# A one-layer diffusion backbone on eight cores: modulation vectors computed in pieces beside the input projection, and the retention stage's first loads issued during the end of attention

## The chip, the cores and the metric

The program runs on all 8 cores of one Trainium2 chip. Each core works on one sample of the batch (4096 latent tokens and 256 context tokens of width 1024) and no core talks to another. The metric is the device time of the slowest core in microseconds.

## The reference, cut to what matters

```python
sh1, sc1, g1, sh2, sc2, g2 = split(silu(c) @ w_ada + b_ada, 6)       # w_ada: 1024 x 6144
csh1, csc1, ...           = split(silu(c_ctx) @ w_ada + b_ada, 6)
hx = rmsnorm(x, norm1_g) * (1 + sc1) + sh1 ; hc = the same of ctx with csc1, csh1
xq xk xv xrq xrk xrv xrg xga xgb = split(hx @ w_in)                  # w_in: 1024 x 6656
o_na  = neighbourhood attention(xq, xk, xv; context keys; bias)
o_ret = bidirectional chunked retention(rope(xrq), rope(xrk), xrv), normalised, * silu(xrg)
merged = sigmoid(xga) * (o_na @ w_proj_na) + sigmoid(xgb) * (o_ret @ w_proj_ret)
x = x + g1 * (merged @ w_out)
hx2 = rmsnorm(x, norm2_g) * (1 + sc2) + sh2
x = x + g2 * conv_ffn(hx2)          # w_up, depthwise conv, silu(a) * val, w_down
y = rmsnorm(x, final_norm_g)
```

Only sh1, sc1 (columns 0 to 2047 of w_ada) are needed to begin. g1, sh2 and sc2 are used from the retention stage on, g2 in the last stage.

## The kernel before

Every engine runs one list of instructions, written out by hand, with semaphores between them (`w.wait_ge`). `Ev` counts are waited for at most once per value.

**Stage 0 (modulation).** SyncE loads `w_ada` in twelve chunks of 1024 x 512 f32 (2 MB each) into two buffers `wa`. TensorE multiplies each: eight chunks as columns (`L401`, 32 matmuls of 128x128 by 2 columns), four as rows for the gates g1, g2 (`L407`, 8 matmuls of 512 columns). GpSimd's queue meanwhile loads seven column blocks of `w_in` as bf16 (`w1`). VectorE adds the biases. The row results go to DRAM (`gbc`). `end0` makes every engine wait for all of it, the store to DRAM too.

**Stage 1 (projection and attention).** The work is cut into slots. `groups` is a list of 236 projection groups (NS = 236): 12 of the context tokens (n = 8) and 28 for each of 8 blocks of 512 tokens (4 k, 4 q, and v, rq, rk, r0, r1 for four tiles). In slot s TensorE does group s, one pair (128 queries by 128 keys) of attention, and what tables put there: the transposes of a token tile (`x_at`, L744), of rotated q and k (`q_at`), of an attention output (`o_at`), a state update of retention (`s_at`). Three banks of PSUM are handed round in the order of the list `ring`. Attention is S (L790, TensorE), T = S + bias (L888, VectorE, four buffers), P = exp(T) (L631, ScalarE), PV (L807, TensorE). VectorE multiplies by the rotary tables (L867), GpSimd adds them up (L959). `btab`, the bias table (4.35 MB), is loaded where stage 0's buffers were. After slot 235 the pairs of the last three query tiles are left: this stretch is called the tail. SyncE stores all results in the order of the slots.

**Stage 3 (retention output, gates, merging)** goes over 32 chunks, last first, with loads two chunks ahead (`sp3_ld`: K, qT, kT, V, sfi, hxi, oN). Weights come over GpSimd's queue: `wrg` in slot 218, `wg` and `wpn` in slot 236, `wpr` and `wo` after `end1`. `end1` makes each engine wait for every store of stage 1. Then `act3_tab` and `dve3_tab` make the decay tables from `c2`. **Stage 5** is the ConvFFN.

## Time and profile before

| | us |
|---|---|
| median of 3 runs | 2638.07 (2636.98 to 2696.29) |
| the profiled execution, its own time | 2641.26 |
| its span on the slowest core (core 3) | 2639.7 |
| spans of the 8 cores | 2624.5 to 2639.7 |
| TensorE busy | 2423.6 (92%) |
| VectorE, ScalarE, GpSimd busy | 1414.1, 1230.5, 960.3 |

The span is from the first to the last instruction of the core. The profiled execution lies 3.2 us above the median of the runs. Queue q1 ("hardware dynamic") carries what SyncE issues, q0 ("software dynamic") what GpSimd issues; both move their data on the same 16 DMA engines.

### The profile page before, as it was taken

The numbers are of one execution on the slowest core, as the hardware profiler recorded it, in microseconds if no ns is written. First come the engines' busy times: TensorE is split into PE (matmuls) and PEld (weight loads), VectorE is DVE, ScalarE is ACT, GpSimd is POOL, SyncE is SP. The second block draws the span as 40 slices with busy tenths as digits, with TensorE's granted clock in tenths as the row PEclk, the third lists the DMA queues.
The fourth block names the chain that finished last, engine by engine and source line by source line (L and its number), as shares of the span: only waits on it lengthen the run. The fifth ranks groups of instructions, "written<-read, shape, count | busy, mean of one in ns | idle before, by whom it ended". The sixth has DMA issues, their size and how long they took to land.

```text
span 2639.7 us, 48438 instructions; the slowest of 8 cores (2624.5 to 2639.7 us)
## 1 busy us (share of the span) xinstructions
PE 2423.6 (92%) x15268; PEld 1276.6 (48%) x15268; DVE 1414.1 (54%) x2840; ACT 1230.5 (47%) x1843; POOL 960.3 (36%) x1452
## 2 busy tenths in 40 slices
PE   5878999999998399999999998489999999999998
PEld 5754555555555155555555554244444444444443
DVE  0004677777776245555555554276777655444552
ACT  0013677777767245544444453255555434333331
POOL 1002222222222155555555554353444433333433
PEclk9868999999998599999999999699999999999999
DMA  9744343243337934434343344797325123331222
GB/s 220 197 150 165 111 115 109 77 117 97 95 89 127 191 103 120 119 114 119 112 118 112 109 120 92 138 149 131 62 53 114 63 86 102 102 102 58 86 70 81
DMA packets 330187, 296.81 MB, mean 112 GB/s; under 512 B 177874, under 2 KB 279122, under 8 KB 329556
## 3 DMA queue, kind: packets, MB, share of 16 engines
q1 hardware_dynamic: 286820, 257.56, 33.8%
q0 software_dynamic: 43120, 36.18, 10.0%
q8 instruction: 129, 2.11, 0.3%
q14 instruction: 118, 0.97, 0.1%
HBM read 231.55 MB, written 98.31 MB: 125 GB/s over the span
## 4 chain that ended last, share of the span: by engine, by line
PE 81%; DMA 8%; DVE 5%; ACT 2%; issue 2%; POOL 1%; SPq 0%; DVEq 0%; ACTq 0%; POOLq 0%
PE psum_all L1650 22%; PE psum_all L1153 13%; PE psum_all L1666 12%; PE psum_all L734 8%; PE psum_all L1222 4%; PE psum_all L1203 4%; PE psum_all L729 4%; PE psum_all L401 3%; DMA t_wa<-w_ada 3%; PE psum_all L790 2%; DMA t_h2b<-hx2T 2%; DVE t_hx L842 2%; PE psum_all L807 1%; DVE t_rtmp L867 1%; ACT t_mT L1406 1%
## 5 line engine op out<-in xcount | busy, mean ns | idle before, releaser
L1685 ACT ACTIVATE t_ct<-psum_all,sb_cst 128x512 f32<-128x512 f32 x352 | 272.2, 777 | 259.6 <-PE psum_all L1650 258.8
L1153 PE MATMUL psum_all<-t_w,t_hxi 128*128 128x512 bf16 x1536 | 354.6, 381 | 0.0
L1718 DVE SCALAR_TENSOR_TENSOR t_ct<-psum_all,sb_cst,t_ct 128x512 f32<-128x512 f32 x352 | 260.8, 747 | 145.2 <-ACT t_ct L1685 145.0
L1650 PE MATMUL psum_all<-t_h2b,t_w 128*128 128x512 bf16 x1408 | 309.2, 383 | 27.2 <-DMA t_h2b<-hx2T 27.2
L734 PE MATMUL psum_all<-t_w,t_hx 128*128 128x512 bf16 x1344 | 317.7, 381 | 11.7 <-DVE t_rtmp L867 11.6
L1650 PE MATMUL psum_all<-t_h2b,t4n_wu 128*128 128x512 bf16 x1408 | 305.0, 379 | 0.0
L1790 POOL TENSOR_TENSOR t_hT<-t_ct 128x512 bf16<-128x512 f32 (+1 forms) x176 | 192.0, 1091 | 296.4 <-ACT t_ct L1691 295.6
L1725 DVE SCALAR_TENSOR_TENSOR t_ct<-psum_all,sb_cst,t_ct 128x512 f32<-128x512 f32 x352 | 246.6, 742 | 0.0
L631 ACT ACTIVATE t_PT<-t_T 128x512 bf16<-128x512 f32 x312 | 187.9, 629 | 125.0 <-DVE t_T L888 121.5
L888 DVE TENSOR_TENSOR t_T<-psum_all,t_btab 128x512 f32<-128x512 f32 x308 | 197.7, 684 | 70.3 <-PE psum_all L790 69.5
L1650 PEld LDWEIGHTS psum_all<-t_h2b,t_w 128*128 128x128 bf16 x1408 | 138.8, 99 | 197.4 <-issue 34.6
L1153 PEld LDWEIGHTS psum_all<-t_w,t_hxi 128*128 128x128 bf16 x1536 | 149.6, 98 | 155.2 <-issue 2.5
L1650 PEld LDWEIGHTS psum_all<-t_h2b,t4n_wu 128*128 128x128 bf16 x1408 | 137.7, 98 | 166.2
L734 PEld LDWEIGHTS psum_all<-t_w,t_hx 128*128 128x128 bf16 x1344 | 119.6, 98 | 151.0 <-issue 16.6
L1391 ACT ACT_TABLE_LOAD x32 | 41.1, 1283 | 276.0 <-PE psum_all L1153 267.4
L1666 PE MATMUL psum_all<-t4n_wd,t_hT 128*128 128x512 bf16 (+1 forms) x726 | 167.5, 379 | 0.0
L1666 PE MATMUL psum_all<-t4n_wd,t_hTlo 128*128 128x512 bf16 (+1 forms) x726 | 167.5, 379 | 0.0
L1697 ACT ACTIVATE t_junk<-t_x 128x1024 bf16<-128x1024 f32 (+1 forms) x33 | 34.9, 1056 | 277.9 <-POOL t_x L1801 277.9
L1801 POOL TENSOR_TENSOR t_x<-t_tmp,t_x1b 128x512 f32<-128x512 f32 (+1 forms) x66 | 83.4, 1264 | 154.6 <-DVE t_tmp L1736 154.6
L1222 PE MATMUL psum_all<-t_wo,t_mT 128*128 128x512 bf16 x512 | 123.5, 385 | 16.6 <-ACT t_mT L1406 16.6
L401 PE MATMUL psum_all<-t_sc,t_wa 128*128 128x2 f32 x512 | 109.6, 352 | 31.2 <-DMA t_wa<-w_ada 31.2
L959 POOL TENSOR_TENSOR t_qkr<-t_rtmp 128x256 bf16<-128x256 f32 x64 | 46.5, 726 | 252.1 <-DVE t_rtmp L867 252.1
(151 smaller groups left out, 3752.5 us busy)
## 6 DMA issues: line engine op xcount, KB each, us to landing
t_xt<-x SPq DMA_DIRECT2D x64, 512.0 KB, 4.2
t_wa<-w_ada SPq DMA_DIRECT2D x12, 2048.0 KB, 11.6
x<-t_x SPq DMA_DIRECT2D x32, 512.0 KB, 2.9
t_h2b<-hx2T SPq DMA_DIRECT2D x16, 1024.0 KB, 11.3
t_x1b<-x SPq DMA_DIRECT2D x32, 512.0 KB, 5.5
y<-t_x SPq DMA_DIRECT2D x31, 512.0 KB, 2.9
...
```

What stands on the lines that cost most here:

```text
L401: i = w.e.matmul(pcol[:, j * 4 + cch, :], wt[:, ko, cch * 128:(cch + 1) * 128], sc[:, ko, :], start=(ko == 0), stop=(ko == 7))
L631: w.e.activation(PT_all[:, u % 4, :], src, AF.Exp).then_inc(S1["a_P"].sem, 1)
L734: i = w.e.matmul(pb[:, :], hx[:, ko, i_ * 128:(i_ + 1) * 128], w1[:, ko, c0:c0 + 512], start=(ko == 0), stop=(ko == 7))
L888: w.e.tensor_tensor(Tv, Sv, btab[:, e0:e0 + 2, g:8:2, :].rearrange("p e h q -> p h e q"), ALU.add).then_inc(S1["v_T"].sem, 1)
L1153: i = w.e.matmul(pb[:, :], hv[:, ko, :], wt[:, ko, c0:c0 + 512], start=(ko == 0), stop=(ko == 7))
L1222: i = w.e.matmul(pb[:, :], mT_all[:, j % 2, k * 128:(k + 1) * 128], wo[:, k, nh * 512:(nh + 1) * 512], start=(k == 0), stop=(k == 7))
L1650: i = w.e.matmul(banks[UP_BANKS[u % 6]][:, 0:FB], wu[:, k, part * 1408 + fp * 128:part * 1408 + (fp + 1) * 128], h2b_r[q % 2][:, k, :], st ...
L1666: i = w.e.matmul(banks[4 + nh][0:m, :], src, wd[:, fp, nh * 512:(nh + 1) * 512], start=(fp == 0), stop=(fp == 21))
L1685: w.e.activation(ct_all[:, F % 3, part, 2:FB + 2], banks[UP_BANKS[u % 6]][:, 0:FB], AF.Identity, scale=cw[:, fch, 0:1], bias=cbias[:, fch: ...
L1718: w.e.scalar_tensor_tensor(ct[:, 1:FB + 1], pu[:, 0:FB], cw[:, fch, 1:2], ct[:, 1:FB + 1], ALU.mult, ALU.add).then_inc(S5["v_c1"].sem, 1)
L1725: w.e.scalar_tensor_tensor(ct[:, 0:FB], pu[:, 0:FB], cw[:, fch, 2:3], ct[:, 0:FB], ALU.mult, ALU.add).then_inc(S5["v_c2"].sem, 1)
L1790: w.e.tensor_tensor(hT_all[:, q % 2, fp, 0:n], ct_all[:, F % 3, 0, 0:n], ct_all[:, F % 3, 1, 0:n], ALU.mult).then_inc(S5["g_h"].sem, 1)
```

## The change

1. **Stage 0** computes only the first four chunks of `w_ada` (sh1, sc1), in four buffers. The first two token tiles are loaded and normalised ahead of them. `end0` is gone. GpSimd issues the loads of `w1` only after the four chunks have landed, each block with a semaphore of its own, in the order k, v, rk, r0, r1, q, rq.
2. **The other 4096 columns** of `w_ada` are 16 vectors d of 256 columns, each loaded as 8 pieces of 128x256 f32, with a ninth piece of biases for the 8 vectors that are gates: 136 pieces. Piece i belongs to slot 14 + 8i/5. SyncE loads it three pieces ahead (`sp1_piece`), GpSimd multiplies it by silu(c) and adds it up (`pool1_mac`), and two slots after the eighth piece TensorE sums over partitions with a matmul by ones (`pe1_d`, a new item "d" of the ring) and VectorE adds the bias (`dve1_d`).
3. **Memory**: `regA` holds one hx buffer and the token tiles (two instead of three); it is laid out so that `wga` (half of the gate weights) lies on it and is loaded in slot 212. T has three buffers instead of four.
4. **The tail**: when SyncE reaches slot 241 it waits for all stores of stage 1 but oT (`end1_early`) and issues `c2`, the first two chunks' loads and `S` (`sp3_first`). The decay tables are made by ScalarE in slots 243 to 246 and VectorE in slots 244 to 247. In slot 236 GpSimd issues `wgb`, `wpn`, `wpr`; only `wo` waits for `end1`. oN has its own loads (`sp3_oN`) and semaphores.
5. Stage 3's order on TensorE begins with ga0, sc, ga1, st0, gb0, st1, gb1. The loads of `w_up` over `wpr` wait for `p_pr` 128.

```diff
     def sp0(w):
         w.e.dma_start(out=cst[:, :], in_=cst_d[:, :]).then_inc(S0["cst_ld"].sem, 16)
-        w.e.dma_start(out=badag[:, :], in_=badag_d[:, :]).then_inc(S0["badag_ld"].sem, 16)
-        for j in range(12):
-            w.wait_ge(S0["ada_pe"], j - 1)
...
+        sp1_x(w, 0)
+        sp1_x(w, 1)
+        for j in range(4):
+            w.e.dma_start(out=wa[j][:, :, :], in_=w_ada_d[:, j * 512:(j + 1) * 512].rearrange("(k p) n -> p k n", p=128)
+                          ).then_inc(wa_ld[j].sem, 16)
     def pool0(w):
         w.e.memset(mhalf[:, :], -0.5).then_inc(S0["mh_set"].sem, 1)
-        for cb in range(7):
+        for m in range(4):
+            pool1_rs(w, m)
+        for j in range(4):
+            w.wait_ge(wa_ld[j], 16)
+        for cb in W1_ORDER:
...
     def sp1_x(w, m):
-        w.wait_ge(S1["a_xn"], m - 2)
-        w.e.dma_start(out=xt_all[:, m % 3, :], in_=src).then_inc(x_ld[m % 3].sem, 16)
+        w.wait_ge(S1["a_xn"], m - 1)
+        w.e.dma_start(out=xt_all[:, m % 2, :], in_=src).then_inc(x_ld[m % 2].sem, 16)
+    def sp1_piece(w, i):
+        if i >= 3:
+            d, k = pieces[i - 3]
+            if k < 8:
+                w.wait_ge(S1["g_mac"], 8 * d + k + 1)
+            else:
+                w.wait_ge(S1["v_d"], d + 1)
...
     def sp1(w):
+        w.wait_ge(S0["ada_pe"], 4)
         w.e.dma_start(out=btab[:, :, :, :].rearrange("p e h q -> p (e h q)"), in_=rpbg_d[:, :]).then_inc(S1["btab_ld"].sem, 16)
         sp1_hx(w, 1)
         for s in range(NSLOT + 4):
+            if s == NS + 5:
+                sp3_first(w)
...
     def act1(w):
+            if NS + 7 <= s < NS + 11:
+                act3_tab(w, s - NS - 7)
+    def pe1_d(w, d):
+        w.wait_ge(S1["g_mac"], 8 * d + 8)
+        pe1_free(w, ("d", d))
+        if is_gate(d):
+            i = w.e.matmul(pb[:, 0:256], ones[:, :], acc, start=True, stop=True)
+        else:
+            for c in range(2):
+                i = w.e.matmul(pb[:, 2 * c:2 * c + 2], acc[:, c * 128:(c + 1) * 128], ones[:, 0:2], start=True, stop=True)
...
     def dve1_T(w, p):
-            if il >= 4:
-                w.wait_ge(S1["a_P"], loc_unit[il - 4] + 1)
+            if il >= 3:
+                w.wait_ge(S1["a_P"], loc_unit[il - 3] + 1)
+    def pool1_mac(w, i):
+        if k == 0:
+            w.wait_ge(S1["p_d"], d - 1)
+            w.e.tensor_tensor(acc, wr, scb, ALU.mult).then_inc(S1["g_mac"].sem, 1)
+        else:
+            w.e.tensor_tensor(wr, wr, scb, ALU.mult).then_inc(S1["g_mul"].sem, 1)
+            w.e.tensor_tensor(acc, acc, wr, ALU.add).then_inc(S1["g_mac"].sem, 1)
...
+    def end1_early(w):
+        w.wait_ge(S1["p_ip"], NS)
...
+            w.wait_ge(qr_st[i_], 16 * 16)
+            w.wait_ge(krT_st[i_], 16 * 16)
+        w.wait_ge(S1["s0_st"], 16)
+        w.wait_ge(S1["sf_st"], 16 * 32)
+    def sp3_first(w):
+        end1_early(w)
+        w.e.dma_start(out=c2[:, :], in_=cst2_d[:, 0:768]).then_inc(S3["c2_ld"].sem, 16)
+        sp3_ld(w, 0)
+        w.e.dma_start(out=S_run[:, :], in_=s0_d[:, :]).then_inc(S3["s0_ld"].sem, 16)
+        sp3_ld(w, 1)
...
     def pool3(w):
-        pool3_w(w)
+        pool3_kz(w, 0)
         w.wait_ge(S3["a_tab"], 16)
-        pool3_kz(w, 0)
         pool3_qx(w, 0)
+        end1(w)
+        pool3_wo(w)
```

What that does to the order. ScalarE in the tail, before: the exponentials of the attention (L631) and the copies of its outputs (L659) stand alone, and the first table instruction (L1374) comes behind the last copy, with all the waits of `end1`.

```order
L631 ACTIVATE t_PT<-psum_all 128x512 [waits p_PV,p_S] x4
L631 ACTIVATE t_PT<-t_T 128x512 [waits p_PV,v_T] x4
L659 COPY t_onaT<-psum_all 128x512 [waits p_ot,oT_st1]
L631 ACTIVATE t_PT<-t_T 128x512 [waits p_PV,v_T] x4
L631 ACTIVATE t_PT<-psum_all 128x512 [waits p_PV,p_S] x4
```

The same place now: L672 is the exponential, L700 the copy, L1501 to L1504 are the tables.

```order
L672 ACTIVATE t_PT<-psum_all 128x512 [waits p_PV,p_S] x4
L1501 ACTIVATE t_dtmp<-t_c,sb_cst 128x128 [waits c2_ld]
L1502 ACTIVATE t_dtmp<-t_c,sb_cst 128x128
L1503 ACTIVATE t_xi<-t_c,sb_cst 128x128
L1504 ACTIVATE t_xi<-t_c,sb_cst 128x128
L672 ACTIVATE t_PT<-t_T 128x512 [waits p_PV,v_T] x2
```

Behind the context pairs of query tile 30, ScalarE now waits for `c2` before it goes on with the exponentials.

SyncE's queue at the same place, before: the last four stores of oT stand behind the stores of q and k of tile 31, and then stage 3 begins.

```order
L561 DMA qr<-t_qkT 128x4x128 [waits a_qT]
L563 DMA krT<-t_qkT 128x4x128
L568 DMA oT<-t_onaT 128x4x128 [waits a_ot] x4
L1081 DMA t_c<-consts 128x768 [waits hx_st0,kr_st0,vr_st0,qr_st0,krT_st0,oT_st0,hx_st1,kr_st1,vr_st1,qr_st1,krT_st1,oT_st1,p_ot,sf_st]
L1082 DMA t_S<-s 128x1024
```

Now `c2` and fourteen transfers in all stand between the first of those stores and the other three.

```order
L594 DMA krT<-t_qkT 128x4x128
L599 DMA oT<-t_onaT 128x4x128 [waits a_ot]
L1204 DMA t_c<-consts 128x768 [waits p_ip,v_ip,p_qt,v_sf,v_mod2,gb_st0,hx_st0,kr_st0,vr_st0,qr_st0,krT_st0,gb_st1,hx_st1,kr_st1,vr_st1,qr_st1,krT_st1,s0_st,sf_st]
L1167 DMA t_K<-kr 128x512
L1168 DMA t_qT<-qr 128x4x128
L1170 DMA t_kT<-krT 128x4x128
L1173 DMA t_V<-vr 128x1024
L1174 DMA t_sfi<-sf 128x1024
L1176 DMA t_hxi<-hxT 128x8x128
L1206 DMA t_S<-s 128x1024
```

The wait in front of `c2` no longer has oT_st, but it has krT_st1, the store issued just ahead.

SyncE at the start, now: the bias table `btab` waits for stage 0's matmuls (`ada_pe`), and token tiles 4 to 6 of the list stand behind it, as they did before.

```order
L379 DMA t_wa<-w_ada 128x8x512 x4
L566 DMA t_rope<-rope 128x256 x3
L536 DMA t_regA<-x 128x1024 [waits a_xn] x2
L553 DMA t_wr<-w_ada 128x256 x3
L619 DMA t_btab<-rpbg 128x8704 [waits ada_pe]
L573 DMA hxT<-t_hx 128x8x256 [waits v_hx]
L536 DMA t_regA<-x 128x1024 [waits a_xn] x3
```

The three pieces `wr` are new in this stretch, and only four `w_ada` chunks are left of twelve.

## Rows read from the trace of the kernel before

**Rows 1.** What TensorE waited for, whole span: us in total, times, longest.

```profile
PE psum_all L1136 <- DMA t_oN<-oT: 36.5, 1, 36.5
PE psum_all L401 <- DMA t_wa<-w_ada: 31.2, 3, 22.2
PE psum_all L744 <- ACT t_xn L618: 24.6, 3, 12.9
```

**Rows 2.** Timeline of TensorE up to the first block: start, us, line, shapes, count.

```profile
22.23 27.44 PE L401 MATMUL psum_all<-t_sc,t_wa 128*128 128x2 f32 x128 [22.23 <-DMA t_wa<-w_ada]
...
87.84 16.71 PE L407 MATMUL psum_all<-t_wa,t_screp 128*128 128x512 f32 x32 [5.13 <-DMA t_wa<-w_ada]
...
199.06 1.87 PE L729 MATMUL psum_all<-t_hx,t_w 128*128 128x256 bf16 x8 [2.37 <-DVE t_hx L842]
...
231.09 1.89 PE L729 MATMUL psum_all<-t_hx,t_w 128*128 128x512 bf16 x8
```

**Rows 3.** GpSimd's queue, 0 to 250 us (packets, MB, share), and landing of `t_wa`.

```profile
q0 software_dynamic: 7280, 7.34, 20.2%
...
DMA to landing us min/median/max: 7.8/11.6/33.2
```

**Rows 4.** Timelines of SyncE and ScalarE around token tile 4.

```profile
194.07 0.43 SPq L585 DMA_DIRECT2D t_btab<-rpbg  x1
...
199.46 11.81 SPq L530 DMA_DIRECT2D t_xt<-x  x3
...
216.50 1.06 ACT L613 ACTIVATE t_xn<-t_xt 128x1024 bf16<-128x1024 f32 x1 [14.31 <-DMA t_xt<-x]
```

**Rows 5.** All block slots: PE, PEld, DVE, ACT, POOL busy, clock, DMA share, GB/s.

```profile
231.00:836.00 605.00, 578.45 (x5742) 328.12 (x5739) 422.87 (x918) 422.32 (x705) 148.02 (x221) 1.00 0.36 103
```

**Rows 6.** Single tiles: GpSimd's f32 work on 128x256, VectorE beside it.

```profile
L959 POOL TENSOR_TENSOR t_qkr<-t_rtmp x64: 719/727/733, 253.2 to 831.7; 128x256 bf16<-128x256 f32 x64
...
L867 DVE TENSOR_TENSOR t_rtmp<-psum_all,t_rope x128: 679/681/694, 251.8 to 830.9; 128x512 f32<-128x512 f32 x128
```

**Rows 7.** Timeline of ScalarE in the tail.

```profile
849.17 1.08 ACT L631 ACTIVATE t_PT<-psum_all 128x512 bf16<-128x512 f32 x2 [0.34 <-PE psum_all L790]
...
867.00 0.59 ACT L659 COPY t_onaT<-psum_all 128x512 bf16<-128x512 bf16 x1 [3.53 <-DMA oT<-t_onaT]
...
874.22 0.58 ACT L659 COPY t_onaT<-psum_all 128x512 bf16<-128x512 bf16 x1 [2.41 <-PE psum_all L760]
...
881.88 0.40 ACT L1374 ACTIVATE t_dtmp<-t_c,sb_cst 128x128 f32<-128x128 f32 x1 [7.08 <-DMA t_c<-consts]
882.19 0.39 ACT L1375 ACTIVATE t_dtmp<-t_c,sb_cst 128x128 f32<-128x128 f32 x1
```

**Rows 8.** Timeline of SyncE in the tail and after it.

```profile
842.59 3.18 SPq L563 DMA_DIRECT2D krT<-t_qkT  x1
845.86 29.38 SPq L568 DMA_DIRECT2D oT<-t_onaT  x4
878.12 0.35 SPq L1081 DMA_DIRECT2D t_c<-consts  x1
...
909.19 6.81 SPq L1062 DMA_DIRECT2D t_oN<-oT  x1
```

**Rows 9.** Issue to landing of the krT transfers, 780 to 880 us.

```profile
DMA to landing us min/median/max: 3.2/13.6/20.3
```

**Rows 10.** Packets, MB and share by queue: 834 to 876 us (first row), 850 to 855.

```profile
q0 software_dynamic: 5200, 5.23, 82.1%
...
q0 software_dynamic: 619, 0.62, 82.9%
q1 hardware_dynamic: 622, 0.38, 33.8%
```

**Rows 11.** Timeline of TensorE between the stages.

```profile
873.49 0.58 PE L760 MATMUL psum_all<-sb_identb,t_ona 128*128 128x128 bf16 x4 [1.16 <-DVE t_ona L904]
910.54 0.58 PE L1136 MATMUL psum_all<-t_V,t_Kz 128*128 128x256 bf16 x2 [36.47 <-DMA t_oN<-oT]
```

More of the change, by code:

```diff
@@ L358, in build @@
     wu0_ld = slots("wu0_ld", 6)
-    h2b_ld = slots("h2b_ld", 2)
-    hT_st = slots("hT_st", 2)
-    hTlo_ld = slots("hTlo_ld", 2)
-    x1b_ld = slots("x1b_ld", 3)
-    y_st = slots("y_st", 2)
+    h2b_ld = [qr_st[i].after(16 * 16) for i in range(2)]
+    hT_st = [vr_st[i].after(16 * 17) for i in range(2)]
+    hTlo_ld = [krT_st[i].after(16 * 16) for i in range(2)]
+    x1b_ld = [rope_ld[i].after(16 * (11 if i < 2 else 10)) for i in range(3)]
+    y_st = [kr_st[i].after(16 * 17) for i in range(2)]
     ssA, rtA, rsA = smalls[:, 64:128], smalls[:, 128:192], smalls[:, 192:256]
@@ L488, in build, with is_gate, piece_slot @@
         o_at[s_ + 3 if qt < 31 else s_ + 1] = qt
-    x_slot = {m: s for s, m in x_at.items()}
+    def is_gate(d):
+        return d < 4 or d >= 12
+    pieces = [(d, k) for d in range(16) for k in range(9 if is_gate(d) else 8)]
+    piece_nth = {p: i for i, p in enumerate(pieces)}
+    def piece_slot(i):
+        return 14 + i * 8 // 5
+    piece_at = {}
+    for i_ in range(len(pieces)):
+        piece_at.setdefault(piece_slot(i_), []).append(i_)
+    d_at = {piece_slot(piece_nth[d, 7]) + 2: d for d in range(16)}
     sf_tiles = [33, 32, 32, 33] + list(range(31))
@@ L580, in sp1 @@
     def sp1(w):
-        for m in range(4):
-            sp1_x(w, m)
         for t in range(3):
             sp1_rope(w, t)
+        sp1_x(w, 2)
+        sp1_x(w, 3)
+        for i in range(3):
+            sp1_piece(w, i)
+        w.wait_ge(S0["ada_pe"], 4)
         w.e.dma_start(out=btab[:, :, :, :].rearrange("p e h q -> p (e h q)"), in_=rpbg_d[:, :]).then_inc(S1["btab_ld"].sem, 16)
@@ L601, in sp1 @@
                 sp1_hx(w, m)
+            for i in piece_at.get(s, ()):
+                if i + 3 < len(pieces):
+                    sp1_piece(w, i + 3)
+            if s - 1 in d_at and is_gate(d_at[s - 1]):
+                sp1_gb(w, d_at[s - 1])
             if s - 2 in q_at:
@@ L1014, in build @@
     Pout = psum_all[:, 0:1024]
-    wrg, wg = w1[:, :, 0:1024], w1[:, :, 1024:3072]
+    wrg, wgb, wpr = w1[:, :, 0:1024], w1[:, :, 1024:2048], w1[:, :, 2048:3072]
     def wpn(k, c0):
@@ L1026, in build @@
     for j_ in range(35):
-        for kind, lag, last in (("st0", 0, 31), ("ga0", 0, 32), ("st1", 0, 31), ("ga1", 0, 32), ("sc", 0, 32), ("gb0", 0, 32),
+        for kind, lag, last in (("ga0", 0, 32), ("sc", 0, 32), ("ga1", 0, 32), ("st0", 0, 31), ("gb0", 0, 32), ("st1", 0, 31),
                                 ("gb1", 0, 32), ("rg0", 0, 32), ("rg1", 0, 32), ("tx", 3, 32), ("to", 1, 32),
@@ L1339, in dve3_h2 @@
         h2 = h2_all[:, j % 2, :].rearrange("p (k n) -> p k n", k=8)
+        for i_ in range(2):
+            w.wait_ge(oT_st[i_], 16 * 16)
         w.wait_ge(h2_st[j % 2], 16 * (j // 2))
@@ L1442, in act3, with pool1_wga, pool1_wrg @@
                 act3_cast(w, j + 1)
-    def pool1_w3(w):
+    def pool1_wga(w):
+        w.wait_ge(S1["p_ip"], NS - 28)
+        w.wait_ge(hx_st[1], 16 * 4)
+        w.wait_ge(S1["a_xn"], 34)
+        for cb in range(2):
+            sl = slice(cb * 512, (cb + 1) * 512)
+            w.e.dma_start(out=wga[:, :, sl], in_=w_in_d[:, 4608 + cb * 512:5120 + cb * 512].rearrange("(k p) n -> p k n", p=128)
+                          ).then_inc(S3["wga_ld"].sem, 16)
+    def pool1_wrg(w):
         w.wait_ge(S1["p_ip"], NS - 20)
@@ L1530, in pool3_wu @@
             c0 = part * DFF + cb
+            if part == 1 and n >= 2:
+                w.wait_ge(S3["p_pr"], 128)
             w.e.dma_start(out=w1[:, :, part * 1408 + cb:part * 1408 + cb + k],
```

319 lines of the change are left out of this document (178 added, 141 removed).

## The prediction

> **What bounds the kernel now.** I read the list of TensorE's waits first [rows 1], since TensorE is busy for 92% of the span. Its three largest waits of one kind lie in two places: the start (31.2 us for `w_ada`, 24.6 us for normalised tiles, some of it at the end of stage 3) and the passage from attention to retention (36.5 us at once). Then the timeline of the start [rows 2]: no block of tokens is projected before 231.1 us. Up to 179.5 us TensorE works through twelve chunks: a chunk of columns is half of 27.44 us = 13.7 us, a chunk of rows half of 16.71 us = 8.4 us. In the 605 us of the block slots TensorE is busy for 578 us, so 27 us of idle time are left and a slot lasts 605 / 224 = 2.70 us [rows 5]. Stages 3 and 5 keep their work; I count nothing there, with the row of 36.5 us as the last thing touched.
>
> **Start: the twelve chunks become four.** Ahead of the first chunk stand `cst` and two token tiles, 1.2 MB, about what stood there before (`cst`, `badag`). The first chunk landed at 22.2 us while GpSimd's loads of `w1` ran beside it [rows 2]; those now wait. A 2 MB chunk in the best case took 7.8 us [rows 3], so 3.3 MB take some 12 us and it lands at about 14 us. The others land every 7.8 us at most, faster than TensorE's 13.7 us, so TensorE sets the pace: 14 + 4 x 13.7 = 69 us. VectorE's modulation and two tiles of hx (8 instructions, 2.1 us each) put the first context group at about 75 us, against 199.1 us [rows 2]. That would be a gain of 124 us.
>
> **What is late next is token tile 4.** The first block needs tiles 2 to 5 of the list, and tile 4 stands in SyncE's queue behind `btab` and a store of hx. Before, from the issue of `btab` at 194.07 us to the first use of tile 4 at 216.50 us there are 22.4 us with no other queue at work [rows 4], and from there to the first block 14.6 us [rows 2]. Now `btab` waits for the end of stage 0 (69 us). And the loads of `w1` are not finished by then: they start when all four chunks and tile 3 have landed, which by 7.8 us for 2 MB is at 38 to 40 us, and the seven blocks (7280 packets) took 20.2% of 250 us of the 16 engines = 50.5 us, 7.2 us a block [rows 3]. At 69 us four are in, three are left = 21.7 us of engine time. If the two queues share the engines, tile 4 lands when both amounts are done: 69 + 22.4 + 20 = 111 us, and the first block begins at 111 + 14.6 = 126 us. **Gain 231 - 126 = 105 us.** The bounds: with `w1` no hindrance 69 + 22.4 + 14.6 = 106, a gain of 125 us; with `w1` begun late and shares that favour it 141, a gain of 90 us. I take the middle since in the rows in which both queues have work each gets its part [rows 10].
>
> **Block slots: what is added.** GpSimd gets 128 multiplications and 112 additions of 128x256 f32. The nearest row is the addition of the same shape, 0.727 us [rows 6]: 240 x 0.73 = 175 us on an engine that is busy for 148 of 605 us [rows 5]. A piece costs 1.45 us and has 1.6 slots = 4.3 us, so GpSimd stays at 53% and this is hidden; what it delays is the work of the slot behind it by 1.5 us, where the rotated q and k have five slots until their buffer returns. VectorE's rows of the same shape keep to 679 to 694 ns although GpSimd works at times beside them [rows 6], so I give VectorE no slowing. TensorE gets 16 items. Eight are two f32 matmuls of 2 columns: by the first row, 128 records for 64 matmuls in 27.44 us, one is 0.43 us, so 0.86 us, 6.9 us in all. Eight are one f32 matmul of 256 columns: one of 512 is 16.71 / 16 = 1.04 us (some of them slower than the rest), half is 0.5 us, 4 us in all. That is 11 us of work on the engine that sets the pace. Each item also takes a bank of a ring of three and waits for VectorE, and T with three buffers lets VectorE run one unit less ahead of ScalarE: 0 to 25 us, I take 4, because VectorE and ScalarE are each idle for 30% of the stretch [rows 5]. **Cost 15 us**, from 8 (half of the matmul work falls into gaps) to 38. The transfers of the pieces, 17 MB in 600 us, go into a DMA share of 0.36 [rows 5] and cost nothing unless they come late (a rival).
>
> **The tail.** Now TensorE stops at 874.1 us and starts again at 910.5 us [rows 11], on a load issued after 878 us. The change issues it earlier, but not as early as slot 241 (846 us, where the oT store stands [rows 8]): `end1_early` waits for the store krT of tile 31, issued at 842.6 [rows 8], and the longest krT landing of that stretch is 20.3 us [rows 9], so 862.9. The reason is in the packets: with both queues full each gets about the same number, 619 and 622 in 5 us [rows 10], and the stores have small packets. So `c2` is issued at 863 and lands behind the oT store, whose wait ended at 867.0 [rows 7], at about 869. **Meanwhile ScalarE stands at its first table instruction from 850.3** [rows 7], and with it the exponentials of the last two query tiles: 19 us in which attention does nothing. After that it has what it did from 850.3 to 874.8, 24.5 us, less the 3.5 us in which it waited for an oT store that by now has landed, and 16 table instructions, 0.3 us apart [rows 7], 4.8 us, with 1 us for VectorE's: 869 + 21 + 5.7 = 896. That is when the last copy of oT is done and TensorE may go on. Are the loads there? From 863 the queue holds oT (512 packets), c2 (128) and chunk 0 (2432 by its rows of 128 partitions), at 125 a microsecond, and q0 carries as much as before, 5.2 MB, nearly all of it done by 876 [rows 10]: chunk 0 lands near 884. Chunk 1's transfers hold SyncE up, as the 31 us from 878.1 to 909.2 for the same issues show [rows 8], and behind them stands the oT store of tile 29, for which ScalarE's last copy waits: 863 + 21 = 884 issued without the oN transfers, landed by 893 to 901. I take 897 for the restart. **Gain 910.5 - 897 = 13.5 us.** The bounds: 885 (ScalarE held only until 858), a gain of 26, and 912, a loss of 1.5. `wgb` and `wpr` are in by then or needed 15 us later; `wo` and oN are issued at about 898 and needed 20 and 45 us later.
>
> On this place the Trainium skill has a rule. DMA: Bandwidth & Descriptors, section Queues, rings and completion order, says that each engine goes round between the queue rows with work, one packet at a time. By that a queue with 256-byte packets gets a quarter of the bytes of one with 1 KB packets, whatever is urgent. The trace agrees, with 619 packets against 622 [rows 10]. By that rule alone the whole of chunk 0 would need 3072 / 125 = 25 us from 863, which is 888 and still ahead of 896.
>
> **Smaller edits.** The new order at the head of stage 3 moves 0.2 us pieces among matmuls of 1.7 us, with no wait there in any row; the wait for `p_pr` 128 falls where GpSimd waits for the same matmuls' results anyway. Nothing for both.
>
> **Sum**, against the profiled execution: 2641.3 - 105 + 15 - 13.5 = 2537.8 us; 3.2 us less on the scale of the median: **2535 us**, 4% faster.
>
> **Rivals.**
> - *The passage closes altogether.* `c2` lands before ScalarE asks, the 36.5 us go and so does the wait for oT: 2641.3 - 105 + 15 - 37 - 3 = 2511. For it: the oT store's wait shows only 3.5 us. Against it: krT's 20.3 us. Chance 0.17.
> - *The oT stores pay.* Chunk 1's small packets keep SyncE until 895 and oT of tile 29 lands at 915: restart 20 us later, 2555. For it: 31 us for these issues before. Against it: q0 ends near 878. Chance 0.13.
> - *T with three buffers binds.* 308 additions each wait 0.1 to 0.15 us for ScalarE, 30 to 45 us, 2572. For it: ScalarE waits on VectorE's T for most of its idle time and TensorE has 27 us of slack in 605. Against it: PSUM has only three banks for S as well. Chance 0.09.
> - *The pieces set the pace* and the kernel gets slower. Three buffers; a load is issued only after the piece three before it is used. If a load takes L us, a piece takes (L + 1.5) / 3. With L of 4 to 6 us that is 2.5 us at most. It decides from L = 11.5 us, where a piece takes its 4.3 us; the gain of 103 us is gone at 4.3 + 103 / 136 = 5.1 us a piece, L = 13.7, and at L = 16 (5.8 us) the kernel takes 2535 + 1.5 x 136 = 2739. Loads do take 15 to 20 us where q0 is full [rows 9], but it is full for some 30 us of these 605. Chance 0.02 for the whole of it.
> - *The start gains 124 us*, `w1` being in by then: 2516. Chance 0.12.
>
> **How the numbers follow.** My forecast has 0.47. The range, 2500 to 2578, leaves out the two ends below and above with no more than 2 in 10. A measurement of this kernel tells 2% (52.8 us, so 2585.3) from no change: faster by more 0.94, within 2% 0.04, slower 0.02.
>
> **What the profile after would show.** TensorE's last L412 at 69 us, first context group at 75, first block at 126, the wait before it on a tile of x. The last blocks of `w1` and `btab` side by side on both queues from 69 us. A slot of 2.75 to 2.8 us, 16 f32 items. In the tail one wait of ScalarE on `c2` of 15 to 20 us, and TensorE idle in the same place, then a pause of a few us before stage 3. It is wrong if ScalarE does not wait for `c2`, if first block and context groups are not 50 us apart, or if TensorE waits at the new "d" items.

## The result and the profile after

The changed kernel takes 2539.58 us (median of 4 runs, 2535.51 to 2756.1) where the kernel before took 2637.53 us beside it (4 runs, 2636.98 to 2696.29). The ratio is **0.9624, with a 95% interval from 0.9602 to 0.9646**: 3.8% faster. In some runs of either kernel the four cores of one half of the chip are granted a lower TensorE clock and take some per cent longer; such runs are left out of all ratios (here the longest of each kernel, below one of *late pieces*, one of *loads first*, three of four of *T with three buffers* and some of the kernel before beside them). The profiled execution of after took 2540.34 us, its slowest core (5) 2538.8 us.

Four stretches of the span, in us. The first two columns compare the cores that the two profiles show, the last two are medians over all eight cores:

| stretch | before, core 3 | after, core 5 | before, median | after, median |
|---|---|---|---|---|
| start of the first block | 231.1 | 119.0 | 225.8 | 118.4 |
| block slots | 604.2 | 627.7 | 604.2 | 628.0 |
| last group to the first matmul of stage 3 | 75.2 | 61.3 | 74.5 | 61.9 |
| from there to the end | 1729.2 | 1730.8 | 1726.6 | 1723.3 |
| span | 2639.7 | 2538.8 | 2628.9 | 2532.1 |

The start gave 112 us, the slots took 23.5, the passage to retention gave 14, the rest stayed.

What TensorE waited for in after, whole span (us in total, times, longest), answers to [rows 1]:

```profile
PE psum_all L865 <- ACT t_PT L672: 27.8, 15, 21.3
PE psum_all L1789 <- DMA t_h2b<-hx2T: 26.7, 2, 20.4
PE psum_all L789 <- ACT t_xn L659: 26.6, 3, 12.2
...
PE psum_all L775 <- DVE t_Sf L973: 7.1, 1, 7.1
PE psum_all L779 <- DMA t_w<-w_in: 5.4, 1, 5.4
PE psum_all L775 <- DVE t_hx L900: 5.4, 1, 5.4
...
PE psum_all L816 <- POOL t_Kzf L1049: 2.6, 4, 1.1
```

The waits for `w_ada` and for oN are gone. The longest single one is now 21.3 us for an exponential of ScalarE, and there is one of 7.1 us for the copy of the first state S. In before the longest waits of these two kinds are 3.7 and 0.2 us.

The timeline of TensorE at the start, for [rows 2]:

```profile
16.32 54.72 PE L412 MATMUL psum_all<-sb_sc,t_wa 128*128 128x2 f32 x256
76.41 1.86 PE L775 MATMUL psum_all<-t_hx,t_w 128*128 128x256 bf16 x8 [5.37 <-DVE t_hx L900]
...
92.11 3.17 PE L779 MATMUL psum_all<-t_w,t_hx 128*128 128x512 bf16 x8 [5.45 <-DMA t_w<-w_in]
...
107.32 1.01 PE L789 MATMUL psum_all<-sb_identb,t_xn 128*128 128x128 bf16 x8 [12.05 <-ACT t_xn L659]
...
119.03 1.89 PE L775 MATMUL psum_all<-t_regA,t_w 128*128 128x512 bf16 x8
...
139.03 3.57 PE L775 MATMUL psum_all<-t_regA,t_w 128*128 128x512 bf16 x8 [7.15 <-DVE t_Sf L973]
```

Four chunks in 54.72 us without a gap are 13.7 us each, and they end at 71.0. The last row has a second cost: behind the wait for S the same eight matmuls take 3.57 us where they took 1.89 at 119.03, and the granted clock of 136 to 142 us is 0.50, the lower of TensorE's two levels (1.2 for 2.4 GHz):

```profile
136.00:142.00 6.00, 2.96 (x8) 1.07 (x9) 1.29 (x2) 0.00 (x0) 0.07 (x1) 0.50 0.37 122
```

The rows of SyncE and ScalarE for [rows 4], and the packets of both queues in the middle of the load of `btab` (76 to 88 us; packets, MB, share of 16 engines):

```profile
71.11 0.33 SPq L619 DMA_DIRECT2D t_btab<-rpbg  x1
76.80 30.52 SPq L536 DMA_DIRECT2D t_regA<-x  x3
```
```profile
103.46 1.06 ACT L654 ACTIVATE t_xn<-t_regA 128x1024 bf16<-128x1024 f32 x1 [56.73 <-DMA t_regA<-x]
```
```profile
q1 hardware_dynamic: 99, 3.45, 92.5%
q0 software_dynamic: 100, 0.10, 6.5%
```

Packet for packet the two queues are even, 99 to 100. But a packet of `btab` has 3.45 MB / 99 = 35 KB and one of `w1` 1 KB, so for 12 us `w1` all but stands still. `btab` landed 21.0 us after its issue (19.7 in before, with the other queue empty). Token tile 4 was used 32.4 us after that issue, the first block came 15.6 us later.

The block slots, for [rows 5], and the new work of GpSimd (L1069, L1072) with VectorE beside it (L925), for [rows 6]:

```profile
119.00:746.00 627.00, 587.20 (x5771) 333.08 (x5770) 427.60 (x936) 421.90 (x703) 303.07 (x462) 0.99 0.50 132
```
```profile
L1072 POOL TENSOR_TENSOR t_acc<-t_acc,t_wr x112: 721/726/737, 128.9 to 730.6; 128x256 f32<-128x256 f32 x112
L1069 POOL TENSOR_TENSOR t_wr<-t_wr,sb_sc x112: 602/612/626, 128.1 to 729.7; 128x256 f32<-128x256 f32 x112
L925 DVE TENSOR_TENSOR t_rtmp<-psum_all,t_rope x128: 675/680/693, 148.3 to 742.3; 128x512 f32<-128x512 f32 x128
```

TensorE is busy for 8.8 us more than in [rows 5] and idle for 13.3 us more. GpSimd does twice as much and stays under half of the stretch; VectorE's instructions are as long as before.

The tail: SyncE, ScalarE and TensorE, for [rows 7, 8, 11].

```profile
754.16 5.17 SPq L594 DMA_DIRECT2D krT<-t_qkT  x1
...
775.82 0.34 SPq L1204 DMA_DIRECT2D t_c<-consts  x1
782.87 11.75 SPq L1206 DMA_DIRECT2D t_S<-s  x1
799.61 7.79 SPq L599 DMA_DIRECT2D oT<-t_onaT  x3
```
```profile
783.32 0.40 ACT L1501 ACTIVATE t_dtmp<-t_c,sb_cst 128x128 f32<-128x128 f32 x1 [21.78 <-DMA t_c<-consts]
...
806.38 0.59 ACT L700 COPY t_onaT<-psum_all 128x512 bf16<-128x512 bf16 x1 [2.41 <-PE psum_all L805]
```
```profile
785.26 0.90 PE L865 MATMUL psum_all<-t_vring,t_PT 128*128 128x65 bf16 x8 [21.32 <-ACT t_PT L672]
...
807.98 3.57 PE L1278 MATMUL psum_all<-t_wga,t_hxi 128*128 128x512 bf16 x8 [1.74 <-issue]
```

SyncE waits for the last krT transfer until 775.8 and only then issues `c2`. ScalarE, which stands at its first table instruction, waits for it for 21.8 us, and TensorE for ScalarE's exponentials for 21.3 us. Once these are over, attention goes on, and stage 3 begins 1.6 us after the start of ScalarE's last copy of oT.

### The profile page after: what moved, and what is told of

Its sections match the earlier page's. It is cut to its first block, busy times and chain, and to the rows that moved or that the text cites. A ratio compares the mean times of both kernels' runs of the same rounds, so it can differ in the third digit from the quotient of the medians.

```text
span 2538.8 us, 48900 instructions; the slowest of 8 cores (2528.3 to 2538.8 us)
## 1 busy us (share of the span) xinstructions
PE 2349.3 (93%) x14996; PEld 1215.1 (48%) x14996; DVE 1418.3 (56%) x2850; ACT 1231.1 (48%) x1843; POOL 1113.0 (44%) x1693
## 4 chain that ended last, share of the span: by engine, by line
PE 80%; DMA 7%; DVE 5%; ACT 3%; issue 3%; POOL 2%; SPq 1%; DVEq 0%; ACTq 0%; POOLq 0%
PE psum_all L1789 23%; PE psum_all L1805 12%; PE psum_all L1278 12%; PE psum_all L779 8%; PE psum_all L1348 5%; PE psum_all L1329 4%; PE psum_all L775 4%; PE psum_all L412 2%; PE psum_all L848 2%; DMA t_h2b<-hx2T 2%; PE psum_all L865 1%; ACT t_mT L1532 1%; DVE t_rtmp L925 1%; PE psum_all L1319 1%; DMA t_regA<-x 1%
## 5 line engine op out<-in xcount | busy, mean ns | idle before, releaser
L1789 PE MATMUL psum_all<-t_h2b,t_w 128*128 128x512 bf16 x1408 | 309.8, 384 | 26.7 <-DMA t_h2b<-hx2T 26.7
L672 ACT ACTIVATE t_PT<-t_T 128x512 bf16<-128x512 f32 x312 | 188.2, 630 | 135.1 <-DVE t_T L946 128.8
L1278 PE MATMUL psum_all<-t_w,t_hxi 128*128 128x512 bf16 x1024 | 236.5, 379 | 1.1 <-ACT t_sga L1517 1.1
L946 DVE TENSOR_TENSOR t_T<-psum_all,t_btab 128x512 f32<-128x512 f32 x308 | 198.0, 682 | 66.8 <-PE psum_all L848 61.5
L779 PE MATMUL psum_all<-t_w,t_hx 128*128 128x512 bf16 x704 | 169.4, 385 | 11.1 <-DMA t_w<-w_in 5.4
L779 PE MATMUL psum_all<-t_w,t_regA 128*128 128x512 bf16 x640 | 150.6, 380 | 7.0 <-DVE t_rtmp L925 6.1
L1278 PEld LDWEIGHTS psum_all<-t_w,t_hxi 128*128 128x128 bf16 x1024 | 100.1, 98 | 102.1 <-issue 1.4
L1651 POOL TENSOR_TENSOR t_x<-t_x,t_xt 128x512 f32<-128x512 f32 x64 | 80.9, 1264 | 145.8 <-DVE t_x L1458 145.8
L1278 PE MATMUL psum_all<-t_wga,t_hxi 128*128 128x512 bf16 x512 | 122.6, 383 | 2.6 <-issue 1.7
```

The costliest lines, as they stand in the source:

```text
L672: w.e.activation(PT_all[:, u % 4, :], src, AF.Exp).then_inc(S1["a_P"].sem, 1)
L779: i = w.e.matmul(pb[:, :], hx[:, ko, i_ * 128:(i_ + 1) * 128], w1[:, ko, c0:c0 + 512], start=(ko == 0), stop=(ko == 7))
L946: w.e.tensor_tensor(Tv, Sv, btab[:, e0:e0 + 2, g:8:2, :].rearrange("p e h q -> p h e q"), ALU.add).then_inc(S1["v_T"].sem, 1)
L1278: i = w.e.matmul(pb[:, :], hv[:, ko, :], wt[:, ko, c0:c0 + 512], start=(ko == 0), stop=(ko == 7))
L1789: i = w.e.matmul(banks[UP_BANKS[u % 6]][:, 0:FB], wu[:, k, part * 1408 + fp * 128:part * 1408 + (fp + 1) * 128], h2b_r[q % 2][:, k, :], st ...
```

## The experiments

All kernels but *T with three buffers* are after with one edit or a few; times and ratios are against the kernel before on the same chip. "Block", "slots", "passage" and "rest" are the four stretches of the table above, medians over eight cores.

| kernel | time, us | ratio to before (95%) | block | slots | passage | rest |
|---|---|---|---|---|---|---|
| after | 2539.6 | 0.9624 (0.9602 to 0.9646) | 118.4 | 628.0 | 61.9 | 1723.3 |
| c2_early | 2551.4 | 0.9630 (0.9597 to 0.9663) | 118.6 | 630.4 | 56.7 | 1729.3 |
| c2_early_ld1_late | 2549.8 | 0.9624 (0.9596 to 0.9652) | 119.3 | 631.2 | 55.1 | 1737.7 |
| weights_held | 2549.7 | 0.9624 (0.9596 to 0.9652) | 119.2 | 630.5 | 39.9 | 1749.6 |
| loads_first | 2545.9, one run | none | 119.2 | 630.3 | 41.0 | 1746.6 |
| tiles_early | 2542.9 | 0.9598 (0.9556 to 0.9640) | 116.2 | 626.9 | 59.6 | 1725.8 |
| btab_late | 2548.6 | 0.9626 (0.9539 to 0.9714) | 99.6 | 640.7 | 60.9 | 1729.4 |
| pieces_late | 2539.0 | 0.9585 (0.9557 to 0.9613) | 119.0 | 620.2 | 61.0 | 1726.2 |
| one_piece | 2537.3 | 0.9584 (0.9556 to 0.9612) | 118.9 | 617.2 | 62.5 | 1729.3 |
| sums_twice | 2541.0 | 0.9586 (0.9519 to 0.9653) | 118.8 | 624.4 | 61.5 | 1727.3 |
| T with three buffers | 2642.5, one run | none | 230.0 | 604.8 | 73.7 | 1726.2 |
| three_moved | 2515.5 | **0.9521 (0.9488 to 0.9555)** | 97.9 | 618.9 | 59.8 | 1725.5 |

**The passage. `c2` early.** `c2` leaves the head of `sp3_first` and is issued as soon as the place in memory where it lies is free, ahead of the last two krT stores.

```
@@ sp1 @@
+            if s == NS + 1:
+                sp3_c2(w)
             if s == NS + 5:
                 sp3_first(w)
...
+    def sp3_c2(w):
+        w.wait_ge(S1["p_ip"], NS)
+        w.wait_ge(hx_st[0], 16 * 5)
+        w.e.dma_start(out=c2[:, :], in_=cst2_d[:, 0:768]).then_inc(S3["c2_ld"].sem, 16)
     def sp3_first(w):
         end1_early(w)
-        w.e.dma_start(out=c2[:, :], in_=cst2_d[:, 0:768]).then_inc(S3["c2_ld"].sem, 16)
```

> The changed kernel, but c2 is issued in slot 237, as soon as the last projection group has been read and the hx stores are done, and no longer waits for the stores of q and k. Theory A (the tail is lost on ScalarE's wait of 21.8 us for c2 alone): the passage from the last group to the first matmul of stage 3, 61.3 us in the changed kernel, falls to 40 to 43 us, the whole time by 18 to 22 us. Theory B (SyncE's queue is next: the three oT stores stand behind chunk 1's loads and were issued 53 us after the last group, and ScalarE's last copy waits for the first of them): the wait on c2 goes, but the passage is still 56 to 61 us, the whole time falls by 0 to 5 us. I expect B.

The wait for `c2` went and the passage lost only 5 us. The rest is 1729.3 us; it varies from 1723 to 1729 in the kernels whose passage is left alone, so whether it took the 5 us back can't be told, but the ratio did not move. The waits of TensorE (total, times, longest):

```profile
PE psum_all L1284 <- ACT t_onaT L702: 18.5, 1, 18.5
```

The last oT copy, in the timeline of ScalarE, waits for a store:

```profile
807.85 0.59 ACT L702 COPY t_onaT<-psum_all 128x512 bf16<-128x512 bf16 x1 [19.81 <-DMA oT<-t_onaT]
```

Attention finishes earlier and then meets the oT store, which is issued at 802.9 us, behind chunk 1's loads. This is the mechanism of the rival "the oT stores pay". In after it is not seen, because the wait for `c2` covers it. So the 21.8 us of `c2` are worth 5 at most when they are removed alone.

**The loads of chunk 1 behind the oT stores**, added to it:

```
@@ sp3_first, sp3 @@
         w.e.dma_start(out=S_run[:, :], in_=s0_d[:, :]).then_inc(S3["s0_ld"].sem, 16)
+
+    def sp3(w):
         sp3_ld(w, 1)
-
-    def sp3(w):
         sp3_oN(w, 0)
```

> As the run before, and chunk 1's six loads are issued behind the oT stores. If B holds, the oT stores are now in time. What is left is either nothing (theory A's 40 to 43 us for the passage) or chunk 0's own loads, which wait for the stores of q and k and share the engines with GpSimd's 5 MB of weights (theory C): hxi landed 53 us after the last group in the changed kernel, so the passage is 50 to 54 us and the whole time 8 to 11 us below the changed kernel's. I expect C.

TensorE now waits 13.7 us for the same copy and, in stage 3, 8.9 us for `hxi`, chunk 1's first tile. The passage is 55.1 us, the rest 14 us longer than in after (8 to 14 us longer than in the other kernels): what one store gains, the loads behind it lose. The passage of theory C (50 to 54 us) and its gain did not come.

**GpSimd's weights held back**: to that kernel, `wpn` and `wpr` are issued only when chunk 0 has landed.

```
@@ pool1, the issues of the weights of slot 236 @@
+    def pool1_w2(w):
+        w.wait_ge(B_ld[0], 64)
...
@@ pool3 @@
         pool3_kz(w, 0)
+        pool1_w2(w)
```

> As the run before, and GpSimd holds back wpn and wpr (3 MB of its 5) until chunk 0's loads have landed. Theory C: with 2 MB in GpSimd's queue it is empty some 15 us after the last group, SyncE's small packets then go at some 430 a microsecond as they did once that queue was empty, and the passage falls to 40 to 43 us; the whole time is 18 to 22 us below the changed kernel's. If the stores and loads are slow by themselves (their packets, not the sharing), the passage stays at 50 us or more. Danger: wpr late for the first projection of retention, which would show as a wait on it in chunk 1, up to 10 us.

Now the passage really closes, to 39.9 us, 22 less than in after, as theory C had it; its gain in the whole time did not come. TensorE restarts at once and then waits:

```profile
PE psum_all L1284 <- DMA t_hxi<-hxT: 18.5, 1, 18.5
```

The rest is 26 us longer than in after (20 to 26 us longer than in the kernels whose passage is left alone). Behind that wait the clock is at its lower level too: 0.50 from 810 to 830 us, and eight matmuls take 3.57 us for 1.89. A wait inside stage 3 thus costs more than its own length.

**Loads first** keeps `c2` early, leaves chunk 1 where after has it, and holds the two weights until chunks 0 and 1 have both landed.

```
@@ pool1_w2 @@
         w.wait_ge(B_ld[0], 64)
+        w.wait_ge(B_ld[1], 64)
```

> c2 early, chunk 0's and chunk 1's loads issued in slot 241 as in the changed kernel (not behind the oT stores), and GpSimd holds wpn and wpr back until both chunks' loads have landed. With weights_held the passage fell to 39.9 us but the rest of the kernel grew from 1723 to 1750 us (medians over the cores), because TensorE then waited 18.5 us for chunk 1's hxi. Theory C (GpSimd's queue beside small packets is the cause): both chunks' loads now meet only 2 MB of weights, the passage is 40 to 46 us and the rest back at 1725 to 1732 us, together 15 to 20 us below the changed kernel's. Rival: the weights, then issued later still, are waited for at the first projections, and the rest stays above 1740 us.

It shows both sides of the exchange:

```profile
PE psum_all L1284 <- DMA t_hxi<-hxT: 9.7, 1, 9.7
...
PE psum_all L1335 <- DMA t_w<-w_proj_ret: 6.5, 1, 6.5
```

The passage is 41.0, the rest 1746.6: together 1787.6 against 1785.2 in after: the rival holds. Four orders of the same transfers gave passages from 40 to 57 us. The three that have a ratio all have that of after, and in the fourth passage and rest add up as in after. So a wait that is removed ahead of stage 3 returned inside it in the four orders tried. That the bytes which the first chunks need (tokens, weights, stores) set this time is the likely cause, and it is argued only: fewer bytes weren't tried, and a part of what returned is the lower clock behind the new waits.

**The start. Token tiles ahead of `btab`.**

```
@@ sp1 @@
+        sp1_x(w, 4)
+        sp1_x(w, 5)
         w.wait_ge(S0["ada_pe"], 4)
         w.e.dma_start(out=btab...)
...
-            if m is not None and m + 1 < 34:
+            if m is not None and 5 < m + 1 < 34:
                 sp1_x(w, m + 1)
```

> The changed kernel, but the loads of token tiles 4 and 5 of the list are issued ahead of btab, while stage 0's matmuls run. Theory (tile 4's landing behind btab at 103 us sets the first block): TensorE's wait of 12.1 us for it goes, the first block begins at 104 to 108 us instead of 119.0, and the whole time falls by 11 to 15 us. Rival: the last blocks of w1, the fifth to seventh, land so late beside btab that the context groups wait for them instead; then the first block begins at 115 us or later and the gain is under 4 us.

The wait for the tiles goes and the block comes only 2 us earlier, since the blocks of `w1` are late instead, as the rival had it (the slowest core):

```profile
PE psum_all L781 <- DMA t_w<-w_in: 15.7, 2, 7.8
```

`btab` beside them is the reason, as the next kernel shows. **`btab` in slot 16**, with the tiles still early:

```
@@ sp1, in the loop of slots @@
+            if s == 16:
+                w.wait_ge(S0["ada_pe"], 4)
+                w.e.dma_start(out=btab...)
```

> As tiles_early, and btab is issued in slot 16, when w1 has landed. In tiles_early the first block began at 116.2 us (median over the cores) because TensorE waited 15.7 us for blocks of w1, which share the engines with btab. Theory (the sum of bytes decides the start: 4.4 MB of btab is 13 to 20 us): the waits on w1 go and the first block begins at 99 to 104 us, 15 to 19 us ahead of the changed kernel's 118.4. Rival: btab, now landing beside the first block, makes tiles 8 to 10 late or the first attention pairs wait, and the slots take 5 us more than 628.

The first block starts at 99.6 us, 19 us earlier than in after. The slots give 13 of them back, more than the 5 of the rival, and by another wait than the ones it named:

```profile
PE psum_all L779 <- DVE t_Sf L977: 17.6, 1, 17.6
```

VectorE's copy of S waits for the store of the first S. Here that store is issued behind `btab` and lands late beside it; its time from issue to landing on core 5, where TensorE waits 18.5 us:

```profile
DMA to landing us min/median/max: 14.4/14.4/14.4
```

In after the same store takes 3.0 us to land, and the chain costs 7.1 us for another reason: SyncE issues it only after piece loads, which wait for GpSimd.

```profile
129.73 5.24 SPq L553 DMA_DIRECT2D t_wr<-w_ada  x2
135.06 0.38 SPq L606 DMA_DIRECT2D s<-t_Sf  x1
```

**The slots. The pieces later and denser.**

```
     def piece_slot(i):
-        return 14 + i * 8 // 5
+        return 24 + i * 3 // 2
```

> The changed kernel, with piece i in slot 24 + 3i/2 instead of 14 + 8i/5. Theory: the wait of 7.1 us on the state copy comes from SyncE, which stood at the loads of pieces 4 and 5 (each waits for a multiplication on GpSimd) while the store of s0 waited behind them; with no pieces there the wait goes and the slots take 621 us instead of 628. Rival: the store of s0 is slow by itself, as the DMA engines are full at that time, and the slots stay at 626 or more.

With no piece load ahead of it, SyncE issues the store of S at 129.9 us. The wait for S is gone and the clock of 134 to 143 us is 1.00 on every core. The slots lose 7.8 us, about that wait and its lower clock. So of the 24 us, 8 are a wait behind SyncE's queue, and not work. GpSimd's pace is no limit: the denser pieces cost nothing.

The cores of this kernel also show what short falls of the clock go with. Cores 0, 1 and 7, with a clock of 1.00 all through, take 616.2, 618.3 and 616.7 us for the slots. The five others take 620.1 to 623.2, and each has a short stretch at the lower level (clock 0.83 in 714 to 724 us on cores 2 to 5, 0.79 in 174 to 182 us on cores 3 and 6). Before has none in its slots, on any core. Which comes first, the pause or the clock, no run shows.

**One piece for each vector** leaves out seven of eight pieces, that is 7/8 of each sum; the 16 items of TensorE stay.

```
-    pieces = [(d, k) for d in range(16) for k in range(9 if is_gate(d) else 8)]
+    pieces = [(d, k) for d in range(16) for k in ((0, 8) if is_gate(d) else (0,))]
...
-        return 14 + i * 8 // 5
+        return 20 + i * 9
```

> The changed kernel with one piece of each vector instead of eight (the sums of the other seven eighths of w_ada's rows are left out of g1, sh2, sc2 and g2), 24 pieces in slots 20 to 227; the 16 matmuls and VectorE's additions stay. It tells what in the 24 us that the block slots cost more (628.0 against 604.2, medians over the cores) is GpSimd's and SyncE's work on pieces, and what is the matmuls. My sum: matmuls and banks 9 to 15 us, so the slots take 613 to 619 us (the 7 us wait goes as well). Rival 1 (the pieces themselves are to blame, by delaying rotary sums, Kz and stores): 606 to 611. Rival 2 (T with three buffers): 620 or more.

The slots last 617.2 us, 3 us less than with the late pieces, so nearly all of GpSimd's new work and 7/8 of the transfers cost 3 us. The window of the slots (core 5):

```profile
119.00:736.00 617.00, 586.97 (x5769) 333.78 (x5768) 427.38 (x936) 422.60 (x703) 158.65 (x238) 0.99 0.44 110
```

GpSimd's busy time is nearly that of [rows 5], TensorE's is that of after. 13 us over before are left for the 16 items and for T. In the rows, TensorE is busy for 8.5 us more than in [rows 5] and idle for 3.5 more.

**T with three buffers**, in the kernel before:

```
-        T_all = T("t_T", [128, 4, 512], F32)
+        T_all = T("t_T", [128, 3, 512], F32)
-            if il >= 4:
-                w.wait_ge(S1["a_P"], loc_unit[il - 4] + 1)
+            if il >= 3:
+                w.wait_ge(S1["a_P"], loc_unit[il - 3] + 1)
```

> The kernel before, with three buffers of T in the place of four and nothing else changed. Theory A: the buffer costs little, since VectorE's additions find a free buffer nearly always; of the 13 us that the one-piece run left in the block slots, the matmuls and banks of the sums are the cause. Then the slots of before go from 604.2 us to 604 to 608 us, and the time is that of before within 4 us, ratio 1.000 to 1.002. Rival: the buffer is the cause of most of these 13 us; the slots last 612 to 617 us and the ratio is 1.003 to 1.005. The rival named ahead of the result (308 additions that each wait for ScalarE): slots of 635 to 650 us, ratio 1.012 to 1.017.

Theory A holds: 604.8 us against 604.2, on every core from 604.8 to 604.9. Its window (core 5):

```profile
222.00:827.00 605.00, 578.33 (x5730) 327.73 (x5729) 422.57 (x918) 421.60 (x704) 147.87 (x220) 1.00 0.36 103
```

One buffer fewer costs 0.6 us, and the rival of the prediction falls. With one run there is no ratio; it took 2642.5 us, and its slots are what was asked for.

**The sums twice**, on the kernel with late pieces: each f32 matmul of the items is issued a second time into the same place.

```
         if is_gate(d):
+            for c in range(2):
-            i = w.e.matmul(pb[:, 0:256], ones[:, :], acc, ...)
+                i = w.e.matmul(pb[:, 0:256], ones[:, :], acc, ...)
         else:
-            for c in range(2):
+            for c in (0, 1, 0, 1):
```

> The late pieces again, with one addition: each of the sums' f32 matmuls on TensorE is issued twice into the same place (32 records of 128x256 in the place of 16, 64 of 128x2 in the place of 32), so that the values stay and only TensorE's work grows. In after these matmuls are busy for 5.0 and 4.4 us. Theory A: TensorE sets the pace of the slots, so the doubled work is paid in full: slots of 628 to 630 us in the place of 620.2, the time 8 to 10 us over that of the late pieces, and half of what one_piece left in the slots is the matmuls' work. Rival: the matmuls fall into gaps in which TensorE waits for others anyway, and what the slots lost is the turn of the banks and the waits for GpSimd's last addition; then the slots last 620 to 623 us.

The slots went from 620.2 to 624.4 us, between the two theories. The cores of this kernel spread from 621.6 to 630.5 (those of late pieces from 616.2 to 623.2), and core by core the difference is 5.8 us on average. The clock blurs this: among the cores whose clock stays at 1.00 in the slots, six here take 621.6 to 626.1 (median 624.0) and the three of late pieces 616.7 in the median, 7.3 us apart. So between half and three quarters of the 9.4 us of matmuls was paid, the rest fell into gaps. Of the 13 us that *one piece* left, some 5 to 7 are then the matmuls' work and 0.6 is T. The rest, 5 to 8 us, goes with the items (their turn in a ring of three banks, waits ahead of them) and with short stretches at the lower clock, which *one piece* has on seven of its cores: the eighth, core 3, takes 615.1 us. No run took these apart, so that part stays open.

**Three moved**: tiles 4 and 5 ahead, `btab` in slot 18, behind the store of the first S, and the late pieces.

```
-        return 14 + i * 8 // 5
+        return 24 + i * 3 // 2
...
+        sp1_x(w, 4)
+        sp1_x(w, 5)
...
+            if s == 18:
+                w.wait_ge(S0["ada_pe"], 4)
+                w.e.dma_start(out=btab...)
```

> Three edits together: token tiles 4 and 5 stand ahead of btab in SyncE's queue, btab stands in slot 18 behind the store of the first S, and the pieces start at slot 24 with 1.5 slots each. Theory A: each edit takes away a wait and the pieces no longer stand ahead of the store of S, so the start keeps its 19 us (first block at 99 to 101 us) and the slots last 620 to 623 us as with late pieces alone; 26 us less than after, 2514 us on the scale on which after is 2540, ratio about 0.951. Rival: w1's blocks are late for the earlier first block whatever stands in SyncE's queue, and the slots give back 8 to 12 us: slots of 630 to 634 us, 14 to 18 us less than after, ratio about 0.954 to 0.956.

Theory A holds: the block at 97.9 us, the slots 618.9 (both a little below the forecast of 99 to 101 and 620 to 623), 27 us less of span than after. In the timeline of TensorE (core 3) the first block has no wait ahead of it, and the wait for S is down to 3.3 us:

```profile
97.40 1.89 PE L779 MATMUL psum_all<-t_regA,t_w 128*128 128x512 bf16 x8
...
113.57 2.73 PE L779 MATMUL psum_all<-t_regA,t_w 128*128 128x512 bf16 x8 [3.31 <-DVE t_Sf L977]
```

Its interval, 0.9488 to 0.9555, lies wholly below that of after. The parts were seen alone: *tiles early* gave 2 us, *`btab` late* (with the tiles) gave 19 and lost 13, *late pieces* gave 8; together they give about 27, since what *`btab` late* lost is gone. `btab` now stands behind the store of S and the pieces no longer stand ahead of it; which of the two does how much wasn't separated. The clock has a part in the start: 1.00 from 70 to 98 us here (core 1), where in after it was 0.51 from 98 to 111.

## Why the prediction was right, and where a term was mis-sized

2535 was forecast, 2539.6 measured, and the mechanism in each of the three places was in the main the one forecast. Two steps missed: how the two queues share at the start, and the wait for S in the block slots. Their errors, 7 us to the good and 8.5 us to the bad, have opposite signs, so the sum came out closer than its terms, and that is luck. Against the profiled executions the sum was -105 + 15 - 13.5 = -103.5; the spans give -112.1 + 23.5 - 13.9 + 1.6 = -100.9.

- **Four chunks at TensorE's pace.** Forecast 14 + 4 x 13.7 = 69 us, measured 16.3 + 54.7 = 71.0. The pace was exact. TensorE began 2.3 us late, with no wait between the transposes of the second token tile and the first chunk. First context group 76.4 for 75.
- **Token tile 4.** Forecast at 111, measured 103.5; the step "if the two queues share the engines, tile 4 lands when both amounts are done" is what failed, by 7.5 us. The queues shared packets, not bytes: while `btab` moved 3.45 MB, `w1` moved 0.10 (the rows of 76 to 88 us), and `btab` was in 21.0 us after its issue as if it were alone. Only what came behind it, the hx store and the tiles, met the rest of `w1`: 10 us over the 22.4 of the way alone, where the forecast had 20. `w1` paid too: TensorE waited 5.4 us for it. GpSimd also issued it at 45.7 us, for 38 to 40 in the forecast. The first block was at 119.0 for 126, inside the bounds of 106 to 141. It comes 42.6 us after the first context group, and "not 50 us apart" is one of the prediction's own signs of being wrong; the steps above are why. *Tiles early* shows that tile 4 held the block back by only 2 us more than `w1` did.
- **Block slots: the mis-sized term, 23.5 for 15.** Matmul time was near the forecast (9.4 us of busy time for 11), and the assumption that part of it falls into gaps, which stood at the lower bound, is confirmed by *sums twice*. Missing was the wait of 7.1 us for S: the pieces were priced through GpSimd and through the DMA share, never for what stands in SyncE's queue behind a piece load that waits for GpSimd. *Late pieces* shows it to be worth 8 us, the lower clock behind it included. Of the 4 us for banks and T, T has 0.6; banks, turns and clock have more, 5 to 8. The bounds of 8 and 38 us don't follow from the terms given, which make 5.5 (half of 11) and 36 (11 + 25). The other sign of being wrong, TensorE waiting at the "d" items, shows weakly: it idled 4.4 us in all ahead of them.
- **GpSimd hidden.** Forecast at 53% of the stretch, measured 303 of 627, 48%. A multiplication took 0.612 us for the forecast 0.73. *One piece* prices nearly all of it at 3 us, with 7/8 of its transfers.
- **The tail.** `c2` was issued at 775.8 us. The forecast 863 lies on the clock of before; shifted by the 88.6 us by which the last group ended earlier (835.3 and 746.7), it is 774.4. ScalarE went on at 783.3 for 780.4, having waited 21.8 us for 19. TensorE restarted at 808.0 for 808.4. The chain of krT, `c2` and exponentials was the one forecast, and the two errors in it, 3 us each, offset each other: ScalarE's remaining work took 23 us for 26.7. The oT stores behind chunk 1's loads were issued at 799.6 us, 888 on the clock of before, for 884; that cost nothing, since ScalarE's last copy waited only for TensorE.
- **The packets.** In after, 1284 packets of GpSimd's queue and 1284 of SyncE's went in the 10 us from 760 on:

```profile
q0 software_dynamic: 1284, 1.30, 86.3%
q1 hardware_dynamic: 1284, 0.54, 29.6%
```

  That is the rule of the Trainium skill on which the prediction leaned (DMA: Bandwidth & Descriptors, Queues, rings and completion order: an engine goes round the queue rows with work, one packet at a time). The trace agrees, with 1284 against 1284. The same rule at the start, with packets of 35 KB against 1 KB, gives `btab` nearly all the bytes, as the rows of 76 to 88 us show; the prediction used it in the tail and let the queues share by bytes at the start.
- **The rest** was counted at nothing and moved by 1.6 us on the profiled cores, -3.3 in the medians.

Of the rivals, "the passage closes altogether" did not come: *`c2` early* removes the wait it named, and 5 us came of it. "The oT stores pay" was false for after and true as soon as `c2` no longer covered it. "T with three buffers binds" is refuted (0.6 us for 30 to 45). "The pieces set the pace" did not occur: a piece landed 3.0 us after its issue in the median, and GpSimd's multiplications waited for pieces 7 times, 20.9 us in all. "The start gains 124 us" did not come either: 112 in after, nearer to the forecast's 105. It is what *`btab` late* and *three moved* reach, with 126 to 128.
